# Seven Strassen products in all three feed-forward up projections of a one-core Trainium2 kernel

## The chip, the cores and the metric

The kernel runs on one core of one Trainium2 chip. The metric is the device time of one execution in microseconds, the median of three runs. The work is done by five engines with queues of their own: TensorE (PE; its weight loads are PEld), VectorE (DVE), ScalarE (ACT), GpSimd (POOL) and SyncE (SP), which here only issues loads and stores. They order each other by semaphores that the kernel raises and waits on by hand. The order of instructions on each engine is the one in which the source lists them.

## What is computed

The reference runs three transformer-like layers over 512 tokens of width 1024, in float32: a short-convolution mixer, an attention layer with forgetting, and a layer that joins gated linear attention and windowed attention. Each is followed by a feed-forward block. The first two, on which the change bears most, are

```
def conv_ffn(xn, w_up, conv_w, w_down):
    up = xn @ w_up
    a, g = jnp.split(up, 2, axis=-1)
    a = causal_dwconv(a, conv_w)          # three taps along the tokens
    return (jax.nn.silu(a) * g) @ w_down
```

with `xn = rmsnorm(x, g)`, `w_up` of 1024 x 5632 and `w_down` of 2816 x 1024. The third feed-forward block is the same without the convolution.

## The kernel before

**Data.** Features lie on the 128 partitions and the 512 tokens along them. A matrix product in float32 is made from rounded values: each operand is split into a high part (rounded to fp32r) and a low part (what is left), and three matmuls, high times high, high times low and low times high, are summed in PSUM. `XH` and `XL` are the two parts of the normalized input, `HH` and `HL` those of the hidden values (22 tiles), `WH` and `WL` those of the weights, in a ring of four slots (`RING`). SyncE loads 512 KB of weights at a time into `RAW[0..3]`. The norm's scale for each token (`W[0]`) is multiplied in after the product.

**The plain iteration of an up projection.** The up projection has 11 iterations of two halves each. A half makes one tile of a and one of g: TensorE does a unit of 24 matmuls of 512 columns (8 slices of the input features, three matmuls each) for a and one for g, into PSUM banks 0 to 3 (`body` in TensorE's `ffn`, `unit`, L693 to L695). GpSimd splits the weights of a unit in two pieces (L673 high, L676 low), up to four units ahead of TensorE. VectorE's `half` (from L2177) takes a out of its bank with the token scale (L2182), makes the conv of three taps (`conv`, L2070 to L2072), takes g out (L2188), multiplies it with silu(a) (L2191), and makes the low part (L2193). ScalarE makes the silu (L1506) and the high part (L1511). TensorE may use a bank again when VectorE has emptied it (semaphores `ffn_a` and `ffn_g`).

**The iteration with seven products.** In the third up projection (l = 2), iterations 2 to 7 make their two tiles of a by Strassen's scheme (in Winograd's form): the output 256 features x 512 tokens is cut into two by two blocks, the inner dimension into two, and seven products of 4 x 3 matmuls of 256 columns (L784 to L786) take the place of two units of 24 matmuls of 512. The two tiles of g stay plain (L798 to L800). This needs
- four operands from the input, made once: VectorE `operand(0..3)` into `TF` (L2119, L2121, L2123, L2126), ScalarE `operand_high` (L1544), VectorE `operand_low` (L2133);
- sums of the weights for each iteration: VectorE's `add_weights` (L2105, L2107, L2108) into `SUM1`, `SUM2` and `RAW[1]`, and one more on GpSimd (L654);
- eleven roundings for each iteration, called uses 0 to 10: the high part on ScalarE (`round_use`, L1531), the low part on GpSimd (`seven_low`, L650). Uses 0 to 6 are the products' weights, 7 to 10 those of g. They go through eight half slots of the ring, so a use waits for TensorE to be done with the eighth use before;
- five additions that put the products together on VectorE (`seven`, L2148, L2153, L2156, L2158, L2164), two of whose inputs ScalarE copies out of bank 0 (L1551, L1569), and two multiplications by the token scale (L2168). `gated` and `low` then do what the second part of `half` does.

The weights of the next iteration can be loaded over `RAW[0]` and `RAW[1]` when GpSimd has made the low part of use 6. `add_weights(t + 1)` stands in VectorE's list after the fourth addition of iteration t. In ScalarE's list for an iteration t (`seven`) stand: uses 7 and 8, the copy of the first product, uses 9 and 10, the copy of the next one, then uses 0 to 2 of iteration t + 1, silu 0, use 3, silu 1, uses 4 and 5, high part 0, use 6. These iterations are written out, not looped.

## Time and profile before

| | |
|---|---|
| median of three runs | 2081.21 us (2081.11 to 2081.24) |
| profiled execution | 2081.35 us, span 2079.6 us |
| busy: TensorE, VectorE, ScalarE, GpSimd | 2070.1, 1030.7, 545.1, 1516.4 us |
| instructions of the span | 28878 |
| load of HBM | 189.19 MB read, mean 92 GB/s |

The profile is one execution. A busy time is the sum over an engine's instructions, a span the time from the first to the last. The three up projections begin, for VectorE, at about 202, 856 and 1730 us. In a timeline a row gives the start, the length, the engine, the line, the operation with what it writes and reads, and a count if several of a kind follow each other; what stands in brackets behind it is how long the engine had been idle and what released it.

### The profile page before, as it was taken

The page shows a single profiled execution, that of the slowest core. Times are in us where ns is not written, and L with a number is a line of the kernel's source. Part 1 is how long each engine was busy: PE and PEld are TensorE (multiplying, and loading weights), DVE is VectorE, ACT ScalarE, POOL GpSimd, SP SyncE. Part 2 cuts the span into 40 slices and gives each one's busy share as a digit, 9 for nine tenths or more (in the row PEclk, how much of TensorE's full clock was granted, in tenths as well). Part 3 has the DMA queues.
Part 4 walks back from the last instruction along what each step waited for, and adds up shares of the span by engine and source line. Part 5 has one row for each costly group of instructions (what it writes and reads, how often), then busy time and mean ns, then how long its engine had stood idle before and what let it go on. Part 6 is the DMA issues. An engine that isn't in the chain of part 4 may idle for free.

```text
span 2079.6 us, 28878 instructions
## 1 busy us (share of the span) xinstructions
PE 2070.1 (100%) x10328; PEld 1737.9 (84%) x10328; DVE 1030.7 (50%) x1527; ACT 545.1 (26%) x1085; POOL 1516.4 (73%) x1551
## 2 busy tenths in 40 slices
PE   9999999999999999999999999999999999999999
PEld 8888888888788878888888888889888888898887
DVE  6566655521456665755542167436653247663100
ACT  2002111100266674211100044222353114441000
POOL 7888888867864547888877776546545786898675
PEclk9999999999999999999999999999999999999999
DMA  5333333323333223333323332223222332433333
GB/s 158 101 88 102 96 101 91 101 84 92 108 105 89 82 82 86 92 99 93 101 83 97 94 97 76 67 63 102 74 68 71 91 102 81 122 96 97 86 91 96
DMA packets 368176, 192.63 MB, mean 93 GB/s; under 512 B 8672, under 2 KB 364608, under 8 KB 368080
## 3 DMA queue, kind: packets, MB, share of 16 engines
q1 hardware_dynamic: 365280, 186.52, 31.1%
q10 hardware_dynamic: 2800, 4.83, 0.8%
q8 instruction: 60, 0.98, 0.2%
q14 instruction: 36, 0.29, 0.0%
HBM read 189.19 MB, written 2.13 MB: 92 GB/s over the span
## 4 chain that ended last, share of the span: by engine, by line
PE 95%; DVE 3%; ACT 1%; POOL 0%; issue 0%; DMA 0%; SPq 0%; DVEq 0%; ACTq 0%
PE PS L693 20%; PE PS L694 20%; PE PS L695 20%; PE PS L1065 3%; PE PS L1067 3%; PE PS L1066 3%; PE PS L1081 2%; PE PS L1082 2%; PE PS L1083 2%; PE PS L907 1%; PE PS L908 1%; PE PS L909 1%; PE PS L798 1%; PE PS L800 1%; PE PS L799 1%; PE PS L850 1%
## 5 line engine op out<-in xcount | busy, mean ns | idle before, releaser
L676 POOL TENSOR_TENSOR RING<-RAW,RING 128x512 fp32r<-128x512 f32 (+1 forms) x656 | 909.8, 1387 | 54.7
L673 POOL TENSOR_SCALAR RING<-RAW 128x512 fp32r<-128x512 f32 (+1 forms) x656 | 483.8, 738 | 349.5 <-PE PS L1067 92.7
L693 PE MATMUL PS<-XH,RING 128*128 128x512 f32 x1104 | 430.1, 390 | 0.0
L695 PE MATMUL PS<-XH,RING 128*128 128x512 f32 x1104 | 429.5, 389 | 0.0
L694 PE MATMUL PS<-XL,RING 128*128 128x512 f32 x1104 | 429.5, 389 | 0.0
L693 PEld LDWEIGHTS PS<-XH,RING 128*128 128x128 f32 x1104 | 207.2, 188 | 44.1 <-issue 1.1
L694 PEld LDWEIGHTS PS<-XL,RING 128*128 128x128 f32 x1104 | 207.2, 188 | 43.4 <-issue 0.2
L695 PEld LDWEIGHTS PS<-XH,RING 128*128 128x128 f32 x1104 | 207.2, 188 | 42.8
L693 PE MATMUL PS<-HH,RING 128*128 128x512 f32 x528 | 205.6, 389 | 0.0
L695 PE MATMUL PS<-HH,RING 128*128 128x512 f32 x528 | 205.4, 389 | 0.0
L694 PE MATMUL PS<-HL,RING 128*128 128x512 f32 x528 | 205.4, 389 | 0.0
L2065 DVE TENSOR_TENSOR XT<-PS,XT 128x512 f32<-128x512 f32 (+1 forms) x47 | 32.5, 692 | 325.7 <-PE PS L695 325.6
L1506 ACT ACTIVATE W<-W 128x512 f32<-128x512 f32 x66 | 41.8, 633 | 351.2 <-DVE W L2072 309.3
L671 POOL TENSOR_TENSOR COL<-COL 128x1 f32<-128x1 f32 x163 | 35.1, 215 | 115.9 <-PE PS L695 109.4
L693 PEld LDWEIGHTS PS<-HH,RING 128*128 128x128 f32 x528 | 99.1, 188 | 20.7
L695 PEld LDWEIGHTS PS<-HH,RING 128*128 128x128 f32 x528 | 99.1, 188 | 20.7
L694 PEld LDWEIGHTS PS<-HL,RING 128*128 128x128 f32 x528 | 99.1, 188 | 20.3
L1487 ACT ACTIVATE W<-XT 128x512 f32<-128x512 f32 (+1 forms) x40 | 25.3, 633 | 317.6 <-DVE XT L2065 242.0
L1065 PE MATMUL PS<-XH,RING 128*128 128x512 f32 x232 | 95.2, 410 | 0.0
L1081 PE MATMUL PS<-RING,XH 128*128 128x256 f32 x320 | 92.2, 288 | 0.0
L1067 PE MATMUL PS<-XH,RING 128*128 128x512 f32 x232 | 90.7, 391 | 0.0
L650 POOL TENSOR_TENSOR RING<-RAW,RING 128x512 fp32r<-128x512 f32 x54 | 80.0, 1508 | 14.7 <-ACT RING L1531 14.2
(386 smaller groups left out, 3952.3 us busy)
## 6 DMA issues: line engine op xcount, KB each, us to landing
RAW<-in_ffn_w_up SPq DMA_DIRECT2D x88, 512.0 KB, 3.6
RAW<-in_w_in SPq DMA_DIRECT2D x52, 512.0 KB, 3.5
RAW<-in_w_ffn_in SPq DMA_DIRECT2D x44, 512.0 KB, 3.6
RAW<-in_ffn_w_down SPq DMA_DIRECT2D x32, 512.0 KB, 3.6
RAW<-in_a_w_in SPq DMA_DIRECT2D x24, 512.0 KB, 3.6
RAW<-in_b_w_qg SPq DMA_DIRECT2D x16, 512.0 KB, 3.9
RAW<-in_w_kvf SPq DMA_DIRECT2D x16, 512.0 KB, 3.8
RAW<-in_w_ffn_out SPq DMA_DIRECT2D x16, 512.0 KB, 3.9
```

Of the source, the lines that this page charges most:

```text
L650: lo = pool.tensor_tensor(WL[s][:, k, :], SEVEN_SRC[l][q], WH[s][:, k, :].bitcast(F32), ALU.subtract)
L673: hi = pool.tensor_scalar(WH[s][:, k0_:k1, :], RAW[r][:, k0_:k1, :], 1.0, 1.0, ALU.mult, ALU.mult)
L676: lo = pool.tensor_tensor(WL[s][:, k0_:k1, :], RAW[r][:, k0_:k1, :], WH[s][:, k0_:k1, :].bitcast(F32), ALU.subtract)
L693: pe.matmul(o, WH[s][:, k, :], xh[:, k0 + k, :], start=first and k == 0, stop=False)
L694: pe.matmul(o, WH[s][:, k, :], xl[:, k0 + k, :], start=False, stop=False)
L695: mm = pe.matmul(o, WL[s][:, k, :], xh[:, k0 + k, :], start=False, stop=last and k == nk - 1)
L1065: pe.matmul(o, WH[s][:, k, :], xh[:, k, :], start=k == 0, stop=False)
L1066: pe.matmul(o, WH[s][:, k, :], xl[:, k, :], start=False, stop=False)
L1067: mm = pe.matmul(o, WL[s][:, k, :], xh[:, k, :], start=False, stop=k == KT - 1)
L1081: pe.matmul(o, XH[:, k, c], RING[:, s:s + 2, 0, k, :], start=k == 0, stop=False)
L1082: pe.matmul(o, XH[:, k, c], RING[:, s:s + 2, 1, k, :], start=False, stop=False)
L1506: act.activation(u, u, ACT.Silu).then_inc(sem("ffn_silu"), 1)
```

## The change

- `SEVEN`: iterations 3 to 7 of the first two up projections (l = 0 and 1) are made by seven products too, and 2 to 7 of the third as before.
- In all three, ScalarE's order is another: uses 0 to 3 of the next iteration stand together before silu 0 (and before the first conv taps), use 4 before silu 0, use 5 before silu 1, use 6 still after high part 0. The copy of the product that TensorE overwrites waits for the first addition.
- In an iteration with products and a conv, ScalarE makes the first tap (`first_tap`) and VectorE only the other two (`later_taps`), after both multiplications by the token scale.
- At the start: in the first two projections operands 2 and 3 are made in iteration 1, the weight sums and uses 0 to 3 in iteration 2. In the third, the weight sums stand before operand 2, uses 0 and 1 before the rounding of operand 2, and uses 2 and 3 ahead of silu(1, 0).
- The first product is no longer kept in a buffer of its own (`P1U2`), but in the first half of the tile of a, and `SUM2` lies in `W[9]` in all three; the constants that `W[9]` held over the second up projection are loaded ahead of the second down projection.

```diff
-SEVEN = {2: range(2, 8)}
+SEVEN = {0: range(3, 8), 1: range(3, 8), 2: range(2, 8)}
...
-        SUM2 = [at(f"SUM2{l}", [P, 4, P], F32, BIG + 70 * KB if l < 2 else W_at[9]) for l in range(3)]
-        P1U2 = [at(f"P1U2{l}", [P, 2, HALF], F32, BIG + 26 * KB if l < 2 else W_at[7]) for l in range(3)]
+        SUM2 = at("SUM2", [P, 4, P], F32, W_at[9])
...
                     load_narrow(w_in, G_LR)
+                if name == "down1":
+                    sp.wait_ge(unit_done, ph["rest1" if 1 in SEVEN else "up1"].unit(FT // 2 - 1, 0) + 1)
                     sp.dma_start(W[9][:, 0:2 * P], T["consts"][:, C_GF:C_GF + 2 * P]).then_inc(sem("tables"), 16)
...
                 def keep_first(t):

                     act.wait_ge(sem("used"), used_count(l, t, 1))
-                    if t > 0:
-                        act.wait_ge(sem("combined"), combined_count(l, t - 1, 5))
-                    act.copy(P1U2[l][:, 0], PS[:, 0, 0:HALF]).then_inc(sem("taken"), 1)
+                    act.wait_ge(sem("ffn_u" if conv else "ffn_h"), l * FT + 2 * (SEVEN[l].start + t) - 1)
+                    act.copy(first_half, PS[:, 0, 0:HALF]).then_inc(sem("taken"), 1)
+
+                def first_tap(i, q):
+
+                    m = 2 * i + q
+                    act.wait_ge(sem("ffn_a"), m + l * FT + 1)
+                    act.wait_ge(sem("ffn_h"), m + l * FT - 1)
+                    act.activation(W[3 + q][:, 0:S], W[1 + q][:, 0:S], ACT.Copy,
+                                   scale=FC[:, m + l * 3 * FT:m + l * 3 * FT + 1]).then_inc(sem("taken"), 1)
...
                         act.wait_ge(sem("used"), used_count(l, t, 5))
-                        act.wait_ge(sem("ffn_u" if conv else "ffn_h"), l * FT + 2 * i - 1)
-                        to = W[1][:, 2:2 + HALF] if conv else W[3][:, 0:HALF]
-                        act.copy(to, PS[:, 0, 0:HALF]).then_inc(sem("taken"), 1)
+                        act.wait_ge(sem("combined"), combined_count(l, t, 1))
+                        act.copy(first_half, PS[:, 0, 0:HALF]).then_inc(sem("taken"), 1)
                         if more:
-                            round_use(nx)
-                            round_use(nx + 1)
-                            round_use(nx + 2)
+                            for k in range(4):
+                                round_use(nx + k)
+                        if conv:
+                            first_tap(i, 0)
+                            first_tap(i, 1)
+                        if more:
+                            round_use(nx + 4)
                         silu(i, 0)
                         if more:
-                            round_use(nx + 3)
+                            round_use(nx + 5)
                         silu(i, 1)
-                        if more:
-                            round_use(nx + 4)
-                            round_use(nx + 5)
                         high(i, 0)
                         if more:
                             round_use(nx + 6)
...
                     high(0, 1)
-                    operand_high(2)
-                    round_use(0)
-                    round_use(1)
-                    silu(1, 0)
-                    high(1, 0)
-                    operand_high(3)
-                    round_use(2)
-                    round_use(3)
-                    silu(1, 1)
+                    last = SEVEN[l].start - 1
+                    if last > 1:
+                        operand_high(2)
+                        silu(1, 0)
+                        high(1, 0)
+                        operand_high(3)
+                        silu(1, 1)
+                        high(1, 1)
+                        round_use(0)
+                        round_use(1)
+                        silu(last, 0)
+                        high(last, 0)
+                        round_use(2)
+                        round_use(3)
+                    else:
+                        round_use(0)
+                        round_use(1)
+                        operand_high(2)
+                        round_use(2)
+                        round_use(3)
+                        silu(1, 0)
+                        high(1, 0)
+                        operand_high(3)
+                    silu(last, 1)
                     round_use(4)
                     round_use(5)
                     keep_first(0)
-                    high(1, 1)
+                    high(last, 1)
                     round_use(6)
...
+                def later_taps(m, q):
+
+                    x, o = W[1 + q], W[3 + q][:, 0:S]
+                    w = [column(FC, m + (l * 3 + k) * FT) for k in range(3)]
+                    link(dve.scalar_tensor_tensor(o, x[:, 1:S + 1], w[1], o, ALU.mult, ALU.add))
+                    return dve.scalar_tensor_tensor(o, x[:, 2:S + 2], w[2], o, ALU.mult, ALU.add)
...
                         for q in range(2):
                             dve.tensor_tensor(a[q], a[q], W[0][:, 0:S], ALU.mult).then_inc(sem("ffn_a"), 1)
-                            if with_conv:
-                                dve.wait_ge(sem("ffn_a"), m + q + l * FT + 1)
-                                convolve(m + q, q).then_inc(sem("ffn_u"), 1)
+                        if with_conv:
+                            for q in range(2):
+                                dve.wait_ge(sem("taken"), taken_count(l, t, 3 + q))
+                                later_taps(m + q, q).then_inc(sem("ffn_u"), 1)
                         gated(i, 0)
                         low(i, 0)
...
                     half(0, 1)
+                    last = SEVEN[l].start - 1
+                    if last == 1:
+                        add_weights(0)
                     operand(2)
                     operand_low(1)
                     operand_low(2)
-                    add_weights(0)
                     half(1, 0)
                     operand(3)
                     operand_low(3)
                     half(1, 1)
+                    if last > 1:
+                        add_weights(0)
+                        half(last, 0)
+                        half(last, 1)
                     seven()
```

The functions that count semaphores (`taken_count`, `operand_count`, `added_count`, `tf_count`, `t_count`) follow the new order and add no instruction.

## Rows read from the trace of the kernel before

**Rows 1.** page, part 1: busy us, share of the span, instructions
```profile
PE 2070.1 (100%) x10328; PEld 1737.9 (84%) x10328; DVE 1030.7 (50%) x1527; ACT 545.1 (26%) x1085; POOL 1516.4 (73%) x1551
```

**Rows 2.** waits of TensorE: who waited for whom, us in total, times, longest
```profile
PE PS L784 <- POOL RING L650: 1.9, 2, 1.2
```

**Rows 3.** stretches: length, busy us (instructions) of PE, PEld, DVE, ACT, POOL, PEclk, DMA
```profile
1782.46:1803.42 20.96, 20.96 (x133) 19.09 (x132) 14.50 (x17) 10.48 (x20) 19.26 (x14) 1.00 0.34 101
232.48:254.24 21.76, 21.76 (x97) 18.02 (x96) 11.45 (x14) 2.51 (x4) 19.26 (x20) 1.00 0.33 96
```

**Rows 4.** timeline of TensorE: start us, us, line, operation, tiles, count
```profile
232.48 0.39 PE L693 MATMUL PS<-XH,RING 128*128 128x512 f32 x1
254.24 0.39 PE L693 MATMUL PS<-XH,RING 128*128 128x512 f32 x1
906.02 0.39 PE L693 MATMUL PS<-XH,RING 128*128 128x512 f32 x1
1758.96 0.28 PE L784 MATMUL PS<-XH,RING 128*128 128x256 f32 x1
1803.44 0.28 PE L784 MATMUL PS<-XH,RING 128*128 128x256 f32 x1
1824.42 0.28 PE L784 MATMUL PS<-XH,RING 128*128 128x256 f32 x1
```

**Rows 5.** timeline of VectorE, third up projection, one iteration
```profile
1794.44 0.74 DVE L2105 TENSOR_TENSOR SUM<-RAW 128x512 f32<-128x512 f32 x1 [2.72 <-DMA RAW<-in_w_ffn_in]
1797.85 3.36 DVE L2168 TENSOR_TENSOR W<-W,W 128x512 f32<-128x512 f32 x2
1801.14 0.68 DVE L2087 TENSOR_TENSOR W<-PS,W 128x512 f32<-128x512 f32 x1
```

**Rows 6.** timeline of ScalarE, the same iteration
```profile
1801.79 1.13 ACT L1531 CAST RING<-RAW 128x512 fp32r<-128x512 f32 x2
```

**Rows 7.** timeline of GpSimd, the same iteration
```profile
1797.67 1.29 POOL L650 TENSOR_TENSOR RING<-SUM,RING 128x512 fp32r<-128x512 f32 x1 [1.34 <-ACT RING L1531]
1798.92 1.74 POOL L650 TENSOR_TENSOR RING<-RAW,RING 128x512 fp32r<-128x512 f32 x1
1804.15 1.62 POOL L654 TENSOR_TENSOR RAW<-SUM,RAW 128x512 f32<-128x512 f32 x1
```

**Rows 8.** SyncE's load instructions, 1785 to 1798 us: ns min/median/max, first and last start
```profile
L609 SPq DMA_DIRECT2D RAW<-in_w_ffn_in x4: 367/368/584, 1789.2 to 1794.7; - x4
```

**Rows 9.** timeline of VectorE, start of the third up projection
```profile
1734.91 3.44 DVE L2119 SCALAR_TENSOR_TENSOR TF<-XT,PRM,TF 128x256 f32<-128x256 f32 x4
1742.40 1.23 DVE L2133 TENSOR_TENSOR TL<-TF,TH 128x1024 fp32r<-128x1024 f32 x1
1757.43 1.67 DVE L2126 SCALAR_TENSOR_TENSOR TF<-XT,PRM,TF 128x256 f32<-128x256 f32 x4
1760.29 1.23 DVE L2133 TENSOR_TENSOR TL<-TF,TH 128x1024 fp32r<-128x1024 f32 x1 [1.19 <-ACT TH L1544]
1762.04 0.68 DVE L2188 TENSOR_TENSOR W<-PS,W 128x512 f32<-128x512 f32 x1
```

**Rows 10.** timeline of VectorE, starts of first and second up projection
```profile
202.16 0.69 DVE L2182 TENSOR_TENSOR W<-PS,W 128x512 f32<-128x512 f32 x1
210.96 0.68 DVE L2182 TENSOR_TENSOR W<-PS,W 128x512 f32<-128x512 f32 x1
217.94 0.68 DVE L2182 TENSOR_TENSOR W<-PS,W 128x512 f32<-128x512 f32 x1
...
855.87 0.69 DVE L2182 TENSOR_TENSOR W<-PS,W 128x512 f32<-128x512 f32 x1
```

**Rows 11.** timeline of GpSimd, end of the first up projection's twelfth unit
```profile
236.35 1.29 POOL L676 TENSOR_TENSOR RING<-RAW,RING 128x512 fp32r<-128x512 f32 x1
```

**Rows 12.** later conv taps of the plain iterations: ns min/median/max
```profile
L2071 DVE SCALAR_TENSOR_TENSOR W<-W,FC,W x44: 752/1549/1664, 203.4 to 1077.3; 128x512 f32<-128x512 f32 x44
L2072 DVE SCALAR_TENSOR_TENSOR W<-W,FC,W x44: 866/875/1661, 204.4 to 1078.2; 128x512 f32<-128x512 f32 x44
```

More of the change, by code:

```diff
@@ L1584, in seven @@
                     high(SEVEN[l].stop - 1, 1)
+                first_half = W[1][:, 2:2 + HALF] if conv else W[3][:, 0:HALF]
                 if l in SEVEN:
@@ L2161, in seven @@
                         dve.wait_ge(unit_done, ph[f"seven{l}"].unit(i, 1) + 1)
[L2162 to L2164 removed]
+                        dve.tensor_tensor(u2, u2, PS[:, 3, 0:HALF], ALU.subtract).then_inc(done, 1)
                         dve.wait_ge(done, combined_count(l, t, 5))
```

39 lines of the change are left out of this document (21 added, 18 removed).

## The prediction

> **What bounds the kernel now.** I first read the page's first parts: TensorE is busy for 2070.1 of 2079.6 us [rows 1], at full granted clock [rows 3], so time goes away only if TensorE gets less to do, and anything that makes TensorE wait adds to it. Then TensorE's own waits: the longest one is 1.9 us in two pieces, at the start of the products in the third up projection, where it waits for GpSimd's low parts [rows 2]. The other engines looked idle enough on the page (VectorE 50%, ScalarE 26%, GpSimd 73%), but those are averages over stages. So next I read stretches: in a plain iteration of the first up projection VectorE works 11.45 us and GpSimd 19.26 of 21.76; in an iteration of products of the third one VectorE 14.50 and GpSimd 19.26 of 20.96 [rows 3]. GpSimd is near its limit in both. The rest is read from timelines, because the question is which chain closes last.
>
> **Fewer products (ten iterations).** A plain iteration takes 254.24 - 232.48 = 21.76 us, and one with seven products 1824.42 - 1803.44 = 20.98 [rows 4]. That is 48 matmuls of 512 columns at 0.227 against 84 of 256 at 0.120, the 48 of the gate half being the same. Gain 0.78 each, 10 x 0.78 = **-7.8 us** if nothing waits. The Trainium skill (TensorE: Matmul & The Clock Gate, Back-to-back issue gap) gives N/2.4 + 2.5 ns for an isolated gap, which would be 109 against 216 ns, an estimate of 1.2 us for each iteration and 12 for ten; the spacing in the rows is wider for both, and more so for the short ones, so the rows' 0.78 stands.
>
> **Start of the products in the first two up projections.** VectorE must make four operand differences, four low parts and three weight sums before the products, between the halves of the plain iterations, and there they cover nothing. The products' third and fourth banks are free only when VectorE has taken a and g of the last plain half. The fourth product is due 3 x 1.44 = 4.32 us after the start. In the third projection this just fits: products start at 1758.96, due 1763.28, and VectorE's last eviction is the one after 1762.04, done at 1762.7 [rows 4, 9]. The first projection has one plain iteration more, but its halves have a conv. VectorE there starts at 202.16, its first halves take 8.80 and 6.98 us [rows 10], and the fourth product is due at 254.24 + 4.32 = 258.6 [rows 4]. I walk VectorE's new list:
> - half 1 as it was, to 210.96; operands 0 and 1, 1742.40 - 1734.91 = 7.49 with GpSimd busy beside them [rows 9], to 218.45; a low part, 1.23 in the row, 1.8 with half a GpSimd operation to wait for, to 220.25; half 2 at 7.5, to 227.75.
> - operand 2, 3.75, and two low parts, 3.6, to 235.1; then half 3 frees bank 0 at 235.8. TensorE wants it at 232.48 [rows 4]: the first 3.3 us of waiting.
> - GpSimd's last plain splitting is over at 236.35 + 1.29 = 237.6 [rows 11], so from here VectorE is freer: rest of half 3 to 241.4, operand 3, 1.2 of waiting for ScalarE's rounding and a low part, 1.67, 1.19 and 1.15 as in [rows 9], to 245.4, half 4 at 5.6 (an estimate: the 6.98 of [rows 10] with its long tap at the 0.75 of [rows 12], and half an operation of GpSimd less) to 251.0, sums 3.0 (the stretch from 1794.44 to 1797.85 without its 0.4 combination, [rows 5]) to 254.0, half 5 at 5.8, half 6 as far as the eviction of g, 4.6, to 264.4.
> So the fourth product is 5.8 us late. Behind it, ScalarE's rounding of the fifth weight stands after the last silu (0.6), and GpSimd then needs low part, changed sum, two low parts: 1.5 + 1.6 + 1.45 + 1.3, where TensorE would do three products in 4.32. That is 2.2 more: **+8.0 us** for the first projection. For the second, VectorE starts at 855.87 and the products are due at 906.02 [rows 4, 10], 1.9 us tighter, with a first half 1.6 shorter: **+8.2**. Bounds: 3 (halves and operands meet GpSimd as little as after 237.6) to 12 (every low part and operand meets a whole GpSimd operation).
>
> **The loop that feeds the products.** Weights of the next iteration are loaded when GpSimd has the seventh low part of this one. In the third projection the loop is: load issue 1789.2 to the sum's start 1794.44, 5.25 [rows 5, 8]; from there to the end of both scalings 1801.14, 6.70 [rows 5]. After that, in layers with conv, four later taps now stand on VectorE before the gate, then silu and the high part, and ScalarE's seventh rounding is queued behind that high part (high(i, 0) before round_use(nx + 6)). What do the taps cost? Two scalings beside a GpSimd that runs without pause take 3.36, 1.68 each [rows 5]; GpSimd's own operations stretch from 1.29 to 1.74 [rows 7]. The Trainium skill (SBUF — State Buffer, Who interferes with whom) says that a VectorE instruction with two SBUF inputs and a GpSimd one that reads SBUF exclude each other for a whole instruction; the taps have two such inputs, and by that rule none of the four goes by unhindered while GpSimd has work. The rows of the plain iterations have one tap of each half at 1.55 and the other at 0.87 [rows 12], but there every other GpSimd operation has one input. By the rule the four passages below cost 6.9, by the plain rows' mix nothing. I take the scaling's 1.68: it is the nearest row, since GpSimd then has the low parts 4 and 5 and the changed sum to do, 1.6 us each [rows 7]. The loop: 5.25 load + 6.70 + 4 x 1.68 = 6.72 + eviction 0.7 + product 0.7 (GpSimd waits, so it is not hindered) + high part 0.65 + rounding 0.6 (two take 1.13, [rows 6]) + low part 1.3 = **22.6 us**, with semaphores 22.7, against TensorE's 20.98. Two engines fail to keep pace with it: 1.7 us in each of the four passages between five iterations, **+6.9** for each projection. The lead in weights that would absorb it is used up, since TensorE starts the products waiting for GpSimd. Ends: taps at 0.87 give 19.5, which TensorE covers (0); each step at its longest row gives 23.6 (+10.5). The first taps on ScalarE (two of about 0.6) stand beside the third weight's low part, which GpSimd has queued, and cost nothing; the fifth rounding stands behind them but GpSimd still has the fourth to do. If that cover went it would be 1.2 a passage.
>
> **Third projection, reordered.** Sums come before operand 2 and four roundings before the silu, so the third low part no longer makes TensorE wait, and GpSimd starts the fifth without a queue. Of the 1.9 us [rows 2] the changed sum and the low part behind it stay: **-1.1**, from 0 to -1.9. Its later iterations never let TensorE wait and stay at 20.98.
>
> **Small edits at nothing.** The one buffer for the first product is read before it is written over. The tables' load now waits ahead of the second down projection's loads, in SyncE's queue, until TensorE is in the last plain iteration, so the first down weights come some 4 us later; GpSimd needs 4 to split them, and TensorE has three units (16.3 us) still to do. Without that cover it would be 4 us. The turn from products to plain units has 12.3 us of TensorE work for five low parts and one split, 10.5 us.
>
> **Sum.** First: 8.0 + 6.9 - 3.9 = +11.0; second: 8.2 + 6.9 - 3.9 = +11.2; third -1.1. Together +21.1. The profiled execution took 2081.35 (span 2079.6 and 1.75 around it), the median is 2081.21; all terms are differences, so 2081.2 + 21.1 = **2102.3 us**.
>
> **Rivals.** (A) *Only the start waits.* Taps at the plain mix, (1.55 + 0.87) x 2 = 4.8, make the loop 20.8, and TensorE hides it. For: GpSimd pauses whenever it waits for ScalarE. Against: the scalings' 3.36 in the same place. 2102.3 - 13.8 = 2088.5; chance 0.16. (B) *Faster: VectorE and GpSimd hardly meet.* The list before the products has some 45 us of work when nothing hinders it, against 56 from 202.16 to 258.6. If TensorE's waits give VectorE room so that it catches up, and the loop stays under 20.98, only the count of columns is left: 2081.2 - 7.8 - 1.1 = 2072.3. It decides where a tap costs under 1.25 us and operands 0 and 1 together some 4, not 7.5. Against it the 7.49 of [rows 9]; chance 0.17. (C) *Start absorbed, loop not.* Without a late start GpSimd is some 4 us ahead at first, so each projection loses 3 instead of 6.9: 2081.2 - 8.9 + 6 = 2078.3; chance 0.06. (D) *Both at their long end*, 12 and 10.5: 2081.2 + 2 x 18.6 - 1.1 = 2117; chance 0.08. The forecast keeps 0.53.
>
> **Range.** The forecast alone, with loop 22.2 to 23.2 and start 5.5 to 10, spans 2093 to 2112. With A, and not B, C and most of D, 2086 to 2113 holds about 0.8. A change within 0.2% (4.2 us) can't be told from none here. Faster 0.19 (B and part of C), same 0.09 (C and low ends of A), slower 0.72.
>
> **What would show it.** TensorE's waits: on VectorE (a, then g) before the third plain iteration and on GpSimd in the products, some 8 us a start. TensorE's first product of each iteration 22.7 us apart in the first two projections, with VectorE's later taps at 1.68 and GpSimd idle before each seventh low part until ScalarE's rounding. It would be wrong if those starts are 20.98 apart, if the taps show 0.8, or if GpSimd has low parts ready before VectorE frees the banks.

## The result, and the profile after

The kernel with the change takes 2116.17 us (2115.49 to 2116.35), the kernel before beside it 2081.22 (2081.11 to 2081.35): ratio 1.0167, 95% interval 1.0155 to 1.018. It is slower, as forecast, but by 35.0 us and not by 21.1; the time lies 3 us above the range. The profiled execution took 2115.49 us with a span of 2113.5, 33.9 us more than the span before.

Page, part 1, of the kernel after (before: [rows 1]):

```profile
PE 2071.7 (98%) x10688; PEld 1753.1 (83%) x10688; DVE 1163.2 (55%) x1627; ACT 636.3 (30%) x1251; POOL 1501.5 (71%) x1463
```

TensorE is busy for 1.6 us more, where 7.8 less were to come: it has 360 matmuls more (36 in each of ten iterations), some of which run at the lower clock. And it is idle for some 32 us more. Its waits in the kernel after: who waited for whom, us in total, times, longest (before there was one such group in the products, [rows 2]):

```profile
PE PS L793 <- ACT W L1559: 12.3, 7, 3.5
PE PS L793 <- POOL RING L659: 6.7, 7, 1.3
PE PS L702 <- DVE W L2220: 6.1, 4, 2.7
PE PS L793 <- issue: 5.6, 3, 2.2
PE PS L793 <- DVE W L2195: 3.4, 6, 0.6
```

L793 is the first line of the products, L702 that of the plain units; L1559 is ScalarE's copy of the first product out of bank 0, L659 GpSimd's low part, L2220 VectorE's eviction of a, L2195 VectorE's third addition. The places come from TensorE's timeline, first up projection:

```profile
234.50 0.50 PE L702 MATMUL PS<-XH,RING 128*128 128x512 f32 x1 [2.37 <-DVE W L2220]
...
257.19 0.28 PE L793 MATMUL PS<-XH,RING 128*128 128x256 f32 x1
...
261.47 0.39 PE L793 MATMUL PS<-TH,RING 128*128 128x256 f32 x1 [1.24 <-POOL RING L659]
...
264.88 0.36 PE L793 MATMUL PS<-TH,RING 128*128 128x256 f32 x1 [1.72 <-issue]
...
283.71 0.28 PE L793 MATMUL PS<-XH,RING 128*128 128x256 f32 x1
...
293.12 0.36 PE L793 MATMUL PS<-XH,RING 128*128 128x256 f32 x1 [3.50 <-ACT W L1559]
...
309.89 0.28 PE L793 MATMUL PS<-XH,RING 128*128 128x256 f32 x1
...
332.40 0.28 PE L793 MATMUL PS<-XH,RING 128*128 128x256 f32 x1
...
355.61 0.28 PE L793 MATMUL PS<-XH,RING 128*128 128x256 f32 x1
...
378.84 0.39 PE L702 MATMUL PS<-XH,RING 128*128 128x512 f32 x1
```

257.19, 283.71, 309.89, 332.40 and 355.61 are the starts of the five product iterations, 378.84 that of the plain unit behind them. Against an undisturbed 20.98 us [rows 4] the four passages from the second start on cost 5.2, 1.5, 2.2 and 2.2 us, 11.2 together (the sum of the unrounded differences). The same plain unit began at 363.04 before. What lies ahead of the projection is 0.51 us shorter in this execution: VectorE's first eviction, which was at 202.16 [rows 10], is at 201.65. So the projection costs 378.84 - 363.04 + 0.51 = 16.31 us, and the start, by what is left, 16.31 + 3.9 - 11.2 = 9.0. VectorE's first and its last eviction ahead of the products, kernel after:

```profile
201.65 0.69 DVE L2220 TENSOR_TENSOR W<-PS,W 128x512 f32<-128x512 f32 x1
...
264.10 0.68 DVE L2226 TENSOR_TENSOR W<-PS,W 128x512 f32<-128x512 f32 x1
```

In the second projection the unit moves from 1014.82 to 1047.08, 16.46 more, with passages of 6.0, 0.7, 2.2 and 2.2; the start is 9.2. The third moves it from 1887.37 to 1920.73, 1.1 more. Behind TensorE's last matmul the span has 0.6 more.

A steady passage, kernel after. VectorE:

```profile
322.25 0.99 DVE L2144 TENSOR_TENSOR SUM<-RAW 128x512 f32<-128x512 f32 x1 [2.08 <-issue]
...
325.90 3.36 DVE L2205 TENSOR_TENSOR W<-W,W 128x512 f32<-128x512 f32 x2
329.19 1.78 DVE L2118 SCALAR_TENSOR_TENSOR W<-W,FC,W 128x512 f32<-128x512 f32 x1
331.00 1.67 DVE L2119 SCALAR_TENSOR_TENSOR W<-W,FC,W 128x512 f32<-128x512 f32 x1
...
336.00 0.68 DVE L2126 TENSOR_TENSOR W<-PS,W 128x512 f32<-128x512 f32 x1
```

ScalarE:

```profile
337.44 0.62 ACT L1520 CAST HH<-W 128x512 fp32r<-128x512 f32 x1 [0.69 <-DVE W L2129]
337.97 1.14 ACT L1540 CAST RING<-RAW 128x512 fp32r<-128x512 f32 x2
339.01 0.36 ACT L1559 COPY W<-PS 128x256 f32<-128x256 f32 x1
```

GpSimd:

```profile
333.92 1.61 POOL L659 TENSOR_TENSOR RING<-RAW,RING 128x512 fp32r<-128x512 f32 x1
338.72 2.99 POOL L659 TENSOR_TENSOR RING<-RAW,RING 128x512 fp32r<-128x512 f32 x2 [3.19 <-ACT RING L1540]
```

The later taps (L2118, L2119) take 1.78 and 1.67: the forecast's 1.68, not the 0.87 of [rows 12]. GpSimd is idle for 3.19 us before the low part of use 6, as foretold, until ScalarE has rounded use 6 behind high part 0. The new reading is the last row of ScalarE: the copy of the first product (L1559) stands behind high part 0 and two roundings, so it comes at 339.01, and the fifth product, which overwrites that bank, waits for it.

The chain of waits of the kernel after, followed back through the first passage (start, us, what):

```profile
291.57 0.62 ACT RING L1540
...
292.33 1.28 POOL RING L659
...
293.63 0.37 SPq L618
...
294.04 4.82 DMA RAW<-in_ffn_w_up
...
298.94 1.10 DVE SUM L2144
```

Rounding, low part, load, sums: the chain goes on behind them with scalings, taps and gate (L2205, L2118, L2119, L2126) and is at the rounding again. Each turn waits for the turn before, and TensorE is not in it.

### The profile page after: what moved, and what is told of

Read it like the earlier page. It is cut to its first block, busy times and chain, and to the rows that moved or that the text cites. A ratio compares the mean times of both kernels' runs of the same rounds, so it can differ in the third digit from the quotient of the medians.

```text
span 2113.5 us, 29081 instructions
## 1 busy us (share of the span) xinstructions
PE 2071.7 (98%) x10688; PEld 1753.1 (83%) x10688; DVE 1163.2 (55%) x1627; ACT 636.3 (30%) x1251; POOL 1501.5 (71%) x1463
## 3 DMA queue, kind: packets, MB, share of 16 engines
q8 instruction: 75, 1.23, 0.2%
## 4 chain that ended last, share of the span: by engine, by line
PE 79%; DVE 13%; issue 3%; ACT 3%; DMA 2%; POOL 1%; SPq 0%; DVEq 0%; ACTq 0%; POOLq 0%
PE PS L702 14%; PE PS L704 14%; PE PS L703 14%; PE PS L1074 3%; PE PS L1076 3%; PE PS L1075 3%; PE PS L1090 2%; PE PS L1091 2%; PE PS L1092 2%; DMA RAW<-in_ffn_w_up 1%; PE PS L807 1%; PE PS L808 1%; PE PS L809 1%; DVE W L2118 1%; DVE W L2205 1%
## 5 line engine op out<-in xcount | busy, mean ns | idle before, releaser
L685 POOL TENSOR_TENSOR RING<-RAW,RING 128x512 fp32r<-128x512 f32 x576 | 782.0, 1358 | 48.0
L682 POOL TENSOR_SCALAR RING<-RAW 128x512 fp32r<-128x512 f32 x576 | 419.5, 728 | 346.6 <-PE PS L1076 93.0
L702 PE MATMUL PS<-XH,RING 128*128 128x512 f32 x784 | 306.1, 390 | 6.1 <-DVE W L2220 6.1
L704 PE MATMUL PS<-XH,RING 128*128 128x512 f32 x784 | 305.1, 389 | 0.0
L703 PE MATMUL PS<-XL,RING 128*128 128x512 f32 x784 | 305.1, 389 | 0.0
L659 POOL TENSOR_TENSOR RING<-RAW,RING 128x512 fp32r<-128x512 f32 x144 | 210.2, 1483 | 83.5 <-ACT RING L1540 82.8
L702 PE MATMUL PS<-HH,RING 128*128 128x512 f32 x528 | 205.6, 389 | 0.0
L702 PEld LDWEIGHTS PS<-XH,RING 128*128 128x128 f32 x784 | 147.2, 188 | 39.1 <-DVE W L2220 7.7
L703 PEld LDWEIGHTS PS<-XL,RING 128*128 128x128 f32 x784 | 147.2, 188 | 30.7 <-issue 0.2
L704 PEld LDWEIGHTS PS<-XH,RING 128*128 128x128 f32 x784 | 147.2, 188 | 30.4
L702 PEld LDWEIGHTS PS<-HH,RING 128*128 128x128 f32 x528 | 99.1, 188 | 20.6
L807 PE MATMUL PS<-XH,RING 128*128 128x512 f32 x256 | 99.8, 390 | 0.0
L808 PE MATMUL PS<-XL,RING 128*128 128x512 f32 x256 | 99.8, 390 | 0.0
L809 PE MATMUL PS<-XH,RING 128*128 128x512 f32 x256 | 99.6, 389 | 0.0
L1540 ACT CAST RING<-RAW 128x512 fp32r<-128x512 f32 x144 | 85.1, 616 | 43.8 <-POOL RAW L663 17.3
```

Of the source, the lines that this page charges most:

```text
L659: lo = pool.tensor_tensor(WL[s][:, k, :], SEVEN_SRC[q], WH[s][:, k, :].bitcast(F32), ALU.subtract)
L682: hi = pool.tensor_scalar(WH[s][:, k0_:k1, :], RAW[r][:, k0_:k1, :], 1.0, 1.0, ALU.mult, ALU.mult)
L685: lo = pool.tensor_tensor(WL[s][:, k0_:k1, :], RAW[r][:, k0_:k1, :], WH[s][:, k0_:k1, :].bitcast(F32), ALU.subtract)
L702: pe.matmul(o, WH[s][:, k, :], xh[:, k0 + k, :], start=first and k == 0, stop=False)
L703: pe.matmul(o, WH[s][:, k, :], xl[:, k0 + k, :], start=False, stop=False)
L704: mm = pe.matmul(o, WL[s][:, k, :], xh[:, k0 + k, :], start=False, stop=last and k == nk - 1)
```

## The experiments

Line numbers are those of the kernel after, shifted by a few where an edit adds lines. "Passages" are the distances from the second product iteration's start to the third's and so on, the last one to the plain unit behind the products, each less 20.98, in the first projection.

**One part alone: the third projection.** Edit: `SEVEN = {2: range(2, 8)}` in the changed kernel.

> The changed kernel with products in the third up projection alone, as before the change, but with all of the new orders and buffers. Theory (the loss is made in the first two projections, and the third one's new order costs what its start shows, 13.71 us for the first seven products against 12.60): 2081.2 + 1.1 = 2082.3 us. Rival (my forecast for this term): 1.1 us less than before, 2080.1. If the new orders cost something elsewhere it is above 2084.

Measured: 2082.43 us (2081.65 to 2082.63), ratio 1.0006, 0.9997 to 1.0015. It can't be told from no change, but the interval leaves out the -1.1 us of the prediction (a ratio of 0.9995). In its trace the first products stretch is 13.93 us (1758.80 to 1772.73) against 12.60 before (1758.96 to 1771.56), with one wait of 2.14 us in place of two of 1.95 together. The waiting is nearly the same; behind the wait of 2.14, 15 of TensorE's matmuls run at the lower clock.

**One part undone: the third projection's order of before.**

```diff
+                        operand_high(2)
                         round_use(0)
                         round_use(1)
-                        operand_high(2)
-                        round_use(2)
-                        round_use(3)
                         silu(1, 0)
                         high(1, 0)
                         operand_high(3)
+                        round_use(2)
+                        round_use(3)
...
-                    if last == 1:
-                        add_weights(0)
                     operand(2)
                     operand_low(1)
                     operand_low(2)
+                    if last == 1:
+                        add_weights(0)
```

> Only the third projection's start has its old order on VectorE and ScalarE (weight sums behind the low parts, roundings 0 to 3 later). Theory (the earlier roundings put GpSimd's low parts beside VectorE's operand 2 and a product, which makes VectorE's list 1.9 longer up to the last plain half): 1.1 less than the changed kernel in the profile's third projection, 2115.1. Rival (the buffers or the waits are the cause): 2116.2.

Measured: 2115.03 us (2114.76 to 2115.43), ratio 1.0162, 1.0148 to 1.0176, against 1.0167 for the change. The intervals overlap; the ranges of the times don't (2115.49 to 2116.35), and in the trace the third projection's wait of 2.16 us is gone and its first products stretch takes 12.6 us again (13.7 in the changed kernel). Together with the run before, the new order costs about a microsecond where it was to gain one.

**ScalarE's order in the loop: three edits.** First, use 6 ahead of silu 1 and high part 0 (in all three projections):

```diff
                             round_use(nx + 5)
+                            round_use(nx + 6)
                         silu(i, 1)
                         high(i, 0)
-                        if more:
-                            round_use(nx + 6)
```

> ScalarE's rounding of use 6 of the next iteration stands ahead of silu(i, 1) and high(i, 0), in all three projections. Theory (the loop load, sums, scalings, taps, gate, high part, rounding of use 6, low part, load sets the 23.2 us from iteration to iteration): the load comes earlier and the iterations go back to about 21.0, which gives back 1.5 + 2.2 + 2.2 = 5.9 less 0.3 in each of two projections; the first passage keeps its 3.5 us wait for the copy of the first product: about 2105. Rival (VectorE's own list, some 20.9 us of work and the gaps between, is the limit, whatever ScalarE's order): 23.2 stays, 2116.

Measured: 2111.88 us, ratio 1.0147, 1.0132 to 1.0163: half-way. The passages are 6.1, 0.3, 1.3 and 0.9 (8.6 in place of 11.2). The load comes earlier, but TensorE still waits 3.33 us for the copy in the first passage, then 1.07 and 0.65 for the third addition. The third projection lost 2.3 us by the same edit, which hid part of the gain.

Second, in the conv projections the copy of the next iteration's first product ahead of silu 1:

```diff
                         round_use(n + 7)
-                        if t > 0:
+                        if t > 0 and not conv:
                             keep_first(t)
...
                             round_use(nx + 5)
+                            if conv:
+                                keep_first(t + 1)
                         silu(i, 1)
```

> In the two projections with conv ScalarE copies the first product ahead of silu(i, 1) instead of behind high(i, 0) and two roundings. Theory: TensorE no longer waits for it at the fifth product (3.5 + 0.5 + 1.2 + 1.2 us), but from the second passage on it then waits for the weights of use 6, since the loop is unchanged: only the first passage gets shorter, by 1.9, or 3.6 if the slow clock behind its wait goes too: 2109 to 2112. Rival (the copy is the cause of all the passages): all 6.4 us of it in each projection go, 2103 or less.

Measured: 2118.49 us, ratio 1.0178, 1.0162 to 1.0193. The expectation was wrong, and so was its rival. The copy is early, the fifth product no longer waits, and the seventh does, for VectorE's third addition: 4.29, 2.28 and 2.00 us.

Third, both at once, the copy ahead of use 6:

> Both moves together. Theory: all four passages go back to about 21.0 to 21.3 in both projections and only the late start (8.9 us) stays: 2116.2 - 2 x 10.7 = 2095. Rival (VectorE's list is the limit): above 2108. If the two moves simply add up, 2116.2 - 11 - 5.5 = 2099.7.

Measured: 2115.17 us, ratio 1.0162, 1.0146 to 1.0178. The rival's number holds; what part of VectorE's list makes it, the next run asks. TensorE's seventh product of the second iteration:

```profile
297.59 0.55 PE L793 MATMUL PS<-XH,RING 128*128 128x256 f32 x1 [4.59 <-DVE W L2196]
```

VectorE's list ahead of it:

```profile
276.85 1.47 DVE L2145 TENSOR_TENSOR SUM<-RAW 128x512 f32<-128x512 f32 x1 [4.37 <-DMA RAW<-in_ffn_w_up]
...
297.02 0.42 DVE L2196 TENSOR_TENSOR W<-W,PS 128x256 f32<-128x256 f32 x1
```

From the sums to the third addition VectorE takes 297.02 - 276.85 = 20.2 us: sums, scalings, four taps, both gates and both low parts stand ahead of it. So ScalarE's copy was not the cause of the wait by itself; VectorE reached the additions just as late, and hid behind the copy.

**VectorE's order.** The early copy and use 6 stay as in the run before, but in the conv projections alone, and there the second half's product and low part of the iteration before go behind the first three additions (the third projection is left as in the changed kernel); VectorE's part:

```diff
-                        if t > 0:
+                        if t > 0 and not with_conv:
                             gated(i - 1, 1)
...
-                        if t > 0:
+                        if t > 0 and not with_conv:
                             low(i - 1, 1)
...
+                        if t > 0 and with_conv:
+                            gated(i - 1, 1)
+                            low(i - 1, 1)
```

> The changed kernel, in the two conv projections only: the copy of the first product and the sixth rounding stand early on ScalarE, as in e4_both_early, and VectorE's gated product and low part of the previous iteration's second half stand behind its first three additions instead of ahead of them. e4 took 2115.2 us, 1.2 us of it in the third projection, which is left alone here. If what TensorE waits for in e4 is the place of the third addition in VectorE's list (reached 20.3 to 20.9 us after the sums begin), the two operations moved behind it free some 4 us ahead of it, the waits of 4.59, 1.46 and 0.59 us on the third addition go, and the time is 2104 or less. If it is the length of VectorE's list (21.3 to 21.9 us against TensorE's 20.98), the wait comes back at another of its products and the time stays at 2112 to 2115.

Measured: 2108.09 us (2107.69 to 2108.3), ratio 1.0129, 1.0113 to 1.0144. Between the two. The long wait of the first passage goes (4.59 to 1.66), and every passage is now 1.75 to 1.88; a wait of 1.5 us for the third addition comes back in each. A steady iteration of this kernel (stretch, length, then busy us and instructions of PE, PEld, DVE, ACT, POOL, the granted clock, the DMA share and GB/s):

```profile
317.30:340.03 22.73, 21.21 (x133) 19.14 (x133) 21.08 (x21) 10.40 (x19) 18.77 (x13) 1.00 0.32 93
```

and one of the kernel with all edits together, below:

```profile
316.16:338.91 22.75, 21.19 (x132) 19.13 (x133) 21.10 (x21) 10.40 (x19) 18.79 (x13) 1.00 0.32 92
```

VectorE works 21.1 of 22.7 us, and this alone is more than TensorE's 20.98. What is idle are two waits of 0.69 us, one ahead of each low part, for ScalarE's rounding of the high part (VectorE, the kernel with all edits; one of the two):

```profile
318.37 0.69 DVE L2143 TENSOR_TENSOR HL<-W,HH 128x512 fp32r<-128x512 f32 x1 [0.69 <-ACT HH L1520]
```

21.1 + 1.4 leaves 0.25 for all gaps. VectorE is the bound. Part of its 21.1 is time lost to GpSimd: in this stretch two of the weight sums (L2155, L2156 there) take 1.67 and 1.78 us beside GpSimd's low parts, where the changed kernel's take 0.69 and 0.68 at 252.81 and 253.41 with GpSimd idle.

**The suspected cost taken away.** The changed kernel, VectorE's later taps on 8 of 512 tokens (the convolution is left incomplete):

```diff
-link(dve.scalar_tensor_tensor(o, x[:, 1:S + 1], w[1], o, ALU.mult, ALU.add))
-return dve.scalar_tensor_tensor(o, x[:, 2:S + 2], w[2], o, ALU.mult, ALU.add)
+link(dve.scalar_tensor_tensor(o[:, 0:8], x[:, 1:9], w[1], o[:, 0:8], ALU.mult, ALU.add))
+return dve.scalar_tensor_tensor(o[:, 0:8], x[:, 2:10], w[2], o[:, 0:8], ALU.mult, ALU.add)
```

> VectorE's two later conv taps in the iterations with products are made on 8 of the 512 tokens only, so a is left without most of its conv there. Everything else stays in its order. Theory (the four taps, 1.7 us each beside GpSimd, are what makes both VectorE's list and the loop of the weights longer than TensorE's 20.98): all four passages vanish, start unchanged: 2116.2 - 22.4 = 2093.8. Rival (loads, or GpSimd's twelve operations, are the limit, as for the second move's small effect): at least 1 us of each later passage stays, above 2099.

Measured: 2098.52 us, ratio 1.0082, 1.0067 to 1.0098. The passages are 2.2, 0, 0 and 0: with shorter taps the loop is hidden, as the prediction's walk of it says. (They shorten VectorE's own list as well: it works 17.9 us of an iteration's 20.98.) The start still costs 9.0 us, 9.2 in the second projection, and that alone keeps the kernel slower than before. The time is 4.7 us above the expectation, which had counted on the first passage going as well: 4.4 us of the 4.7 are two times its 2.2. And the taps aren't cheap. VectorE:

```profile
324.99 1.25 DVE L2118 SCALAR_TENSOR_TENSOR W<-W,FC,W 128x8 f32<-128x8 f32 x1
326.28 0.23 DVE L2119 SCALAR_TENSOR_TENSOR W<-W,FC,W 128x8 f32<-128x8 f32 x1
326.42 1.32 DVE L2118 SCALAR_TENSOR_TENSOR W<-W,FC,W 128x8 f32<-128x8 f32 x1
327.78 1.33 DVE L2119 SCALAR_TENSOR_TENSOR W<-W,FC,W 128x8 f32<-128x8 f32 x1
```

GpSimd beside it:

```profile
324.48 1.74 POOL L659 TENSOR_TENSOR RING<-SUM,RING 128x512 fp32r<-128x512 f32 x1
326.42 1.31 POOL L659 TENSOR_TENSOR RING<-RAW,RING 128x512 fp32r<-128x512 f32 x1 [0.19 <-ACT RING L1540]
327.80 1.28 POOL L663 TENSOR_TENSOR RAW<-SUM,RAW 128x512 f32<-128x512 f32 x1
```

**The start: three edits.** Products from iteration 4 on, sums and first roundings one iteration later, operands where they were:

```diff
-SEVEN = {0: range(3, 8), 1: range(3, 8), 2: range(2, 8)}
+SEVEN = {0: range(4, 8), 1: range(4, 8), 2: range(2, 8)}
...
```

> Products in iterations 4 to 7 of the first two projections, one iteration later and one fewer, nothing else changed. Theory (late start by VectorE's list, and a first passage that is long because at a late start the weights have no lead): VectorE is in time for the first products, 2.9 us of waiting ahead of the third plain iteration stay, the first passage costs about nothing, the next 1.6 and 2.2, and the gain is 3.1: +3.6 for each projection instead of +16.3: 2081.2 + 7.2 + 1.1 = 2089.5. Rival (each start and each passage costs what it did, whatever the start): one passage of 2.2 and one gain of 0.8 fewer, 2 x 1.4: 2113.4.

Measured: 2109.14 us, ratio 1.0131, 1.0116 to 1.0147; nearer to the rival. There is no wait in the first product iteration and none in the passage behind it (284.40 to 305.38 is 20.98). The later passages cost 3.2, 2.2 and 2.2. But the lateness of VectorE isn't gone; it falls due in the plain iterations, and the first product begins 8.5 us late. TensorE:

```profile
250.00 0.50 PE L702 MATMUL PS<-XH,RING 128*128 128x512 f32 x1 [3.93 <-DVE W L2224]
```

VectorE's operand 3 and its low part:

```profile
242.04 4.09 DVE L2169 SCALAR_TENSOR_TENSOR TF<-XT,PRM,TF 128x256 f32<-128x256 f32 x4
...
247.31 2.04 DVE L2176 TENSOR_TENSOR TL<-TF,TH 128x1024 fp32r<-128x1024 f32 x1 [1.18 <-ACT TH L1553]
```

In the changed kernel GpSimd has stopped splitting by then and the same two take 1.67 and 1.23, as in [rows 9]; here it still splits plain units, and they take 4.09 and 2.04.

The operands spread wider, products from iteration 5, and with it the third projection's old order and the early use 6 of the conv projections. VectorE's start as it comes out for the conv projections (ScalarE's follows it):

```diff
-SEVEN = {0: range(3, 8), 1: range(3, 8), 2: range(2, 8)}
+SEVEN = {0: range(5, 8), 1: range(5, 8), 2: range(2, 8)}
...
                     half(0, 0)
+                    half(0, 1)
                     operand(0)
+                    half(1, 0)
                     operand(1)
                     operand_low(0)
-                    half(0, 1)
                     operand(2)
+                    half(1, 1)
                     operand_low(1)
                     operand_low(2)
-                    half(1, 0)
+                    half(2, 0)
                     operand(3)
                     operand_low(3)
-                    half(1, 1)
+                    half(2, 1)
+                    for j in range(3, last):
+                        half(j, 0)
+                        half(j, 1)
```

> A version meant to be the best: products in iterations 5 to 7 of the first two projections, VectorE's operands spread over the first three plain iterations so that no bank is freed late, use 6 rounded ahead of silu(i, 1) in the projections with conv, the third projection's start in its old order. Theory: no waiting at the start, a lead of 4 us that covers the two passages (0.9 to 1.3 each too long), gain 3 x 0.78 in each: 2081.2 - 4.7 = 2076.5. If VectorE is still late at the products, or the lead is not there, 2079 to 2082.

Measured: 2100.64 us, ratio 1.0095, 1.0079 to 1.011. Both expectations were wrong. The first projection costs only 4.8 us and the second 6.0, but three waits of 2.9, 2.9 and 1.9 us turn up between the up projections, two of them for GpSimd's splitting. With three product iterations the slots of the ring come out in another rotation, and I take it that GpSimd has less lead at the turns of the stages for that; it wasn't tried by itself. Inside the projections the trace does price the spaced start: the first product begins 2.3 us late in the first projection and 3.8 in the second, with one wait of 1.95 us for VectorE each, and in the second with seven matmuls at the lower clock behind it. But the two passages cost 4.0 and 0.9 (3.6 and 0.9 in the second), and three iterations give 2.3, so both projections lose even without the waits between them.

ScalarE's uses 4, 5 and 6 ahead of silu(last, 1) in the conv projections:

```diff
+                    if conv:
+                        round_use(4)
+                        round_use(5)
+                        round_use(6)
                     silu(last, 1)
...
```

> The changed kernel with one edit in the conv projections' start: ScalarE rounds the operands of the products' uses 4, 5 and 6 ahead of the silu of the last plain iteration instead of behind it. In the changed kernel TensorE reaches the first passage between product iterations with no lead: the sixth and seventh product's operands come as it asks for them, and the first passage costs 5.2 us (26.2 to 26.5 us from products to products, against 22.6 to 23.3 later). If the late start is what makes the first passage long, the start's waits of 1.24, 0.30 and 1.28 us mostly go and the first passage shrinks by 3 us or more in each projection: 2104 to 2107. If the first passage is long for itself (the path from the sums through the copy to the fourth to sixth product), it stays at 26 us, and only the start's waits go: 2111 to 2113.

Measured: 2113.42 us (2113.28 to 2114.25), ratio 1.0156, 1.0141 to 1.0172. The first passage falls from 5.2 to 2.6 us and the others are at 2.2, 9.3 together in place of 11.2; but the start costs 0.8 us more, since the silu and with it VectorE's evictions come later (the waits in the first product iteration are 1.26, 2.60, 0.41 and 1.07 in place of 1.24, 1.72, 0.30 and 1.28). So the missing lead does make the first passage long, though the start gives back 0.8 of the 1.9 us that the passages win, and the run with VectorE's additions first shows that an earlier third addition removes the long passage as well.

**All three causes together.** The third projection's old order, the early copy and use 6, VectorE's additions first, and the start's roundings first; the edits are those of the diffs above:

> Together: the third projection in its order of before (e7: -1.1 us), the early copy and sixth rounding in the conv projections (e2: -4.2), VectorE's two operations behind the additions as in e10, the start's roundings ahead of the silu as in e11. If the three causes found so far (late start, ScalarE's copy, VectorE's third addition) are all that TensorE waits for in the two conv projections, the passages shrink to what e5 showed with short taps (2.2, 0, 0, 0) and the time is about 2081.2 - 7.8 + 2 x (8.9 + 2.2) = 2095.6, within 2094 to 2099. If VectorE's list, longer than TensorE's 20.98 us by 0.3 to 0.9, sets the period in place of them, it is 2099 to 2106. In either case slower than before: the start's 8.9 us is more than the 3.9 us that five iterations give.

Measured: 2104.39 us (2104.24 to 2104.56), ratio 1.0112, 1.0096 to 1.0127. It is the second case: the passages are 0, 1.74, 1.79 and 1.79, the period 22.75 us, set by VectorE's list (the rows above). With the start at 9.7 the first projection costs 9.7 + 5.3 - 3.9 = 11.1 us, the second 11.0 more.

**One product iteration fewer, in the third projection alone.** The changed kernel with products in the third projection only, from iteration 3 on.

```diff
-SEVEN = {0: range(3, 8), 1: range(3, 8), 2: range(2, 8)}
+SEVEN = {2: range(3, 8)}
```

> The kernel before with one thing changed: its third projection begins its products at iteration 3 instead of 2, so that one of its six iterations of seven products becomes a plain one. The prediction priced a product iteration at -0.78 us of TensorE's time and put nothing against it at the third projection's start except what late VectorE work costs there (the walk of rows 9). If that iteration gives its full 0.78 us now, the time rises to 2081.2 + 0.8 = 2082.0. If what it gives is paid back at its start, where the profile of before has waits of TensorE of 1.9 us together in the first two product stretches, the time falls by up to 1.1 us, to 2080.1. Between 2080.8 and 2081.6 neither is shown.

The edit is not quite what the expectation calls it. It is made in the changed kernel, so the buffers and ScalarE's order in the loop are the change's, and with products from iteration 3 on the start has the order of the conv projections.

Measured: 2079.6 us (2079.48 to 2079.98; before 2081.25, 2080.72 to 2081.61), ratio 0.9993, 0.9984 to 1.0002. The interval includes 1, so that it is faster is not shown, though the two ranges stay apart. TensorE's longest waits in this kernel:

```profile
PE PS L1394 <- DVE IDLE L2824: 1.1, 1, 1.1
PE PS L859 <- issue: 0.8, 1, 0.8
```

The 1.9 us of [rows 2] are gone for 0.78 us of TensorE's time; the span is 2077.6. From its first matmul to the plain unit behind the products the third projection takes 1.74 us less than before, which is all but some 0.25 of what the span is shorter; with six product iterations (the first run above) it takes 1.33 more than before. Whether the iteration or the order of the start does it was not tried apart.

## Why the prediction was right, and where it was wrong

- **Fewer columns, -3.9 us for five iterations:** right. Product iterations that nothing disturbs take 20.98 us (with short taps, and with products from iteration 4).
- **The start, +8.0 and +8.2:** measured 9.0 and 9.2. The waits on VectorE and in the first products come in the order foretold. The fourth product begins at 264.88, which is 265.39 on the time axis of the kernel before (0.51 more) and 6.8 us behind its due 258.6; the walk said 5.8. The rest is 2.2, as foretold. The four waits up to there add up to only 2.37 + 0.49 + 1.24 + 1.72 = 5.8 us: each costs TensorE some 0.25 us more than its row says (the first products stretch is 5.54 us longer than the undisturbed 10.07 with 4.54 us of waits). That the walk came so near is partly luck. On that same axis the evictions ended 0.9 us later than the walk's 264.4, but the second and third half took 9.1 and 7.7 us where it had 7.5 and 6.3, and the operands and low parts between them 14.2 where it had 16.6.
- **The taps at 1.68:** right (1.67 to 1.78), and this was the choice that mattered against rival A: it puts the loop above TensorE's 20.98. It did not decide the sign, which the start alone makes, as the run with short taps shows.
- **The loop of 22.7 us:** nearly right. By the rows above: load issue to sums 298.94 - 293.63 = 5.31 (5.25 foretold), sums and scalings to 329.19, 6.94 (6.70), taps to 336.00, 6.81 (6.72), to GpSimd's low part 338.72, 2.72 (2.65), low part 1.28 (1.3): 23.1. TensorE's steady distance is 23.2, so steady passages cost 2.2 each where I had 1.7.
- **The step that failed is "1.7 us in each of the four passages".** It took the loop of loads as the only thing that can make TensorE late, and each passage for a steady one. The first is 5.2 and 6.0 us; the four together 11.2 in both projections, 4.3 more than 6.9, and twice that is 8.6 of the 12.8 us that the profiled execution exceeds the sum by. Three things make the first one long. TensorE gets the start's last weights only as GpSimd finishes them, so the first load is issued (271.05) 12.7 us ahead of the next iteration's products where steady passages have 15.6 (with the start's roundings earlier it is 15.7, and the passage falls to 2.6). VectorE comes to the third addition 20 us after the sums, and ScalarE to the copy as late: I had walked the loop to use 6 but not the two other queues that the seven products ask for in the next iteration. And after 3.5 us of waiting the granted clock falls, which adds 1.4 us in the first projection and 2.1 in the second (below).
- **"Third projection, -1.1":** wrong in sign, +1.1. I priced the reordering on VectorE and ScalarE and left GpSimd's queue as it was. With the sums and roundings earlier, GpSimd's low parts run beside VectorE's operand 2 (2.71 us in place of 1.66) and a product (1.58 in place of 0.69); the eviction of a comes later, and the waits in the first products are 2.16 + 1.01 in place of 1.95. The third projection alone and the undone order both bear the sign out, at about a microsecond, which is near to what they can tell.
- **Rival D's number** (2117) is that of the result, by other terms: its start was 12, its loop 10.5. Rival B asked for taps under 1.25 us and operands 0 and 1 together at some 4; they took 1.7 and 6.0. The forecast's own upper end is a slip: with a start of 10 and a loop of 23.2 its terms give 2110, not 2112. Neither that nor the range's 2113 has a term for the first passage.
- **Turn to plain units, buffers, the tables' load at 0:** right as far as the trace can tell; between the up projections nothing but 0.15 us less is left, and behind TensorE's last matmul 0.6 more.

Terms of the profiled execution: 9.0 + 9.2 + 11.2 + 11.2 - 7.8 + 1.1 = 33.9, and the span grew by 33.9.

What stays open: how much of the first passage belongs to lead, third addition and clock each. The additions first and the start's roundings first each remove half or more of it, so the shares overlap. What made the waits between the stages in the run with the spaced start was not tried either.

## What to carry to other kernels

When a loop over loads, splits and sums is new to a stage, walk each queue through one turn, not only the chain that feeds the weights: here three queues (the load loop, ScalarE's copy, VectorE's third addition) were within 1 to 2 us of each other, and each edit that cured one brought up the next, down to VectorE's 21.1 us of work against TensorE's 20.98. Price the first turn apart from the steady ones, because it begins with whatever lead the start has left. And a gain that must be started up is worth its iterations only above a length: 0.78 us each doesn't pay for a start of 9 us in five, and the third projection takes less with five product iterations and no wait at their start than with six and 1.95 us of waits.

## What the runs showed of the chip that I had not expected

**A short instruction is no cheaper when it is shut out.** The taps on 8 columns take 1.25, 1.32 and 1.33 us beside GpSimd's two low parts and its changed sum, and 0.23 where one slips in between. Each of the three ends within 0.03 us of its GpSimd neighbour's end: it is the whole neighbour that is waited for, not a share of bandwidth. This is what the Trainium skill (SBUF — State Buffer, Who interferes with whom) says of a VectorE instruction with two SBUF inputs beside a GpSimd one that reads SBUF; these rows are its plainest case here.

**Waiting costs twice.** After the 3.5 us wait TensorE runs at its higher level for a microsecond, then at the lower (1.2 GHz) for 3.2 us, and then again at the higher one (kernel after, TensorE):

```profile
294.14 0.38 PE L795 MATMUL PS<-XH,RING 128*128 128x256 f32 x1
294.32 0.41 PE L793 MATMUL PS<-XH,RING 128*128 128x256 f32 x1
294.53 0.41 PE L794 MATMUL PS<-XL,RING 128*128 128x256 f32 x1
...
297.52 0.32 PE L793 MATMUL PS<-XH,RING 128*128 128x256 f32 x1
```

15 matmuls lie 0.213 us apart in place of 0.12: 1.4 us. Behind the same wait in the second projection it is 23 matmuls, 2.1 us. The granted clock (third from the end) of the stretch around it, and of the one in the second projection, kernel after:

```profile
290.00:300.00 10.00, 6.88 (x41) 6.74 (x42) 6.98 (x11) 5.34 (x11) 7.67 (x6) 0.83 0.52 155
960.00:970.00 10.00, 8.62 (x45) 8.31 (x46) 7.62 (x11) 4.42 (x9) 8.83 (x6) 0.67 0.64 183
```

Products from iteration 4, behind the wait of 3.93 us:

```profile
250.00:255.00 5.00, 5.00 (x15) 3.95 (x16) 4.26 (x5) 1.10 (x2) 1.18 (x1) 0.66 0.37 105
```

In the kernel before, whose longest wait in the projections is 1.2 us, no stretch of 10 us lies below 0.995. Over the three up projections of all the traces here, of TensorE's waits of 1.0 to 1.9 us none of 88 had matmuls at the lower clock close behind it, of 42 from 1.9 to 2.8 us 17 had, and of 12 from 3.3 to 4.6 us all 12. The same wait went either way in different runs: 2.39 us ahead of the third plain iteration with a lower clock in the kernel with all edits, and without one in products from iteration 4. So a wait of 2 us or more is priced with up to some 2 us on top; the longest stretch here had 25 of the short matmuls at the lower clock, 2.3 us.
